# Second block's attention: each head's keys in a 128-partition tile of their own, the other half zero

## The diff under test

The keys of each head get a tile of 128 partitions of their own. The f32 keys (`keys_exact`) lie in `gv`, the fp32r copies (`keys_high`) in two slots of `qkr2` and in two tiles that lie over part of `gk`; `gv` and `gk` are written again later in the layer. In each key tile the half of the other head is zero, so a product over all 128 partitions with the two-head query tile gives the one head's scores. VectorE zeroes four halves ahead of the first projection of each layer, writes the last step of the rotary embedding of each key tile in two halves, and ScalarE copies four key tiles where it copied two.

```diff
+            with ExitStack() as padded:
+                sb("before_padded", [P, GH + 2, SEQ], on=padded)
+                padded_keys = sb("padded_keys", [P, 2, SEQ], F32R, on=padded)
...
+        keys_high = [qkr2[:, NA, :], qkr2[:, NA + 1, :], padded_keys[:, 0, :], padded_keys[:, 1, :]]
+        keys_exact = gv
...
-                        pe.matmul(ps[:, STAT[i], :], qkr2[r:r + 64, t, qb * P:(qb + 1) * P], qkr2[r:r + 64, NA + t, :],
-                                  start=True, stop=False)
+                        pe.matmul(ps[:, STAT[i], :], qkr2[:, t, qb * P:(qb + 1) * P], keys_high[h], start=True, stop=False)
...
-                    pe.matmul(ps[:, ROT[kt % 2], q0:], za[r:r + 64, NA + t, kt * P:(kt + 1) * P], za[r:r + 64, t, q0:],
+                    pe.matmul(ps[:, ROT[kt % 2], q0:], keys_exact[:, h, kt * P:(kt + 1) * P], za[:, t, q0:],
                               start=True, stop=False)
...
-                        order.told(act.activation(qkr2[:, i - 3, :], za[:, i - 3, :], ACT.Copy), qkr2_ready, L, i - 3)
+                        if i - 3 < NA:
+                            order.told(act.activation(qkr2[:, i - 3, :], za[:, i - 3, :], ACT.Copy), qkr2_ready, L, i - 3)
+                        else:
+                            h = 2 * (i - 3 - NA)
+                            order.step(act.activation(keys_high[h], keys_exact[:, h, :], ACT.Copy))
+                            order.told(act.activation(keys_high[h + 1], keys_exact[:, h + 1, :], ACT.Copy), qkr2_ready, L, i - 3)
...
+                for h in range(AH):
+                    r = 64 * (h % 2)
+                    order.step(dve.memset(keys_exact[64 - r:128 - r, h, :], 0.0))
...
-                    order.told(dve.tensor_tensor(z, tb2[:], probs2[:, 2 + i % 2, :], ALU.subtract), rope2_ready, L, i)
+                    if i < NA:
+                        order.told(dve.tensor_tensor(z, tb2[:], probs2[:, 2 + i % 2, :], ALU.subtract), rope2_ready, L, i)
+                        return
+                    for e in range(2):
+                        r = slice(64 * e, 64 * e + 64)
+                        ins = dve.tensor_tensor(keys_exact[r, 2 * (i - NA) + e, :], tb2[r, :], probs2[r, 2 + i % 2, :], ALU.subtract)
+                        if e == 0:
+                            order.step(ins)
+                        else:
+                            order.told(ins, rope2_ready, L, i)
```

More of the change, by code:

```diff
@@ L1121, in scores @@
                 def scores(h, b):
-                    t, r = h // 2, 64 * (h % 2)
+                    t = h // 2
                     if h == 0 and b == 0:
@@ L1140, in scores_turned @@
                 def scores_turned(h, kt):
-                    t, r, n, q0 = h // 2, 64 * (h % 2), h * TB + kt, kt * P
+                    t, n, q0 = h // 2, h * TB + kt, kt * P
                     if n >= 2:
                         pe.wait_ge(E2_ready.sem, E2_ready.at(L, n - 2))
-                    pe.matmul(ps[:, ROT[kt % 2], q0:], za[r:r + 64, NA + t, kt * P:(kt + 1) * P], za[r:r + 64, t, q0:],
+                    pe.matmul(ps[:, ROT[kt % 2], q0:], keys_exact[:, h, kt * P:(kt + 1) * P], za[:, t, q0:],
                               start=True, stop=False)
```

## The computation

```python
def dilated_attention_mixer(aq, ak, av, positions):
    Bn, S, _ = aq.shape
    shp = (Bn, S, ATTN_HEADS, ATTN_HEAD_DIM)          # 1, 512, 4, 64
    q = rotary(aq.reshape(shp).astype(jnp.float32), positions) * (ATTN_HEAD_DIM ** -0.5)
    k = rotary(ak.reshape(shp).astype(jnp.float32), positions)
    v = av.reshape(shp).astype(jnp.float32)
    outs, lses = [], []
    for window, dilation in DILATED_PATTERNS:
        o, lse = dilated_window_attention(q, k, v, window, dilation)
        outs.append(o)
        lses.append(lse)
    wts = jax.nn.softmax(jnp.stack(lses, axis=0), axis=0)
    o = jnp.einsum('pbsh,pbshd->bshd', wts, jnp.stack(outs, axis=0))
    return o.reshape(Bn, S, ATTN_WIDTH_2)
```

## The kernel as it stood

| what | value |
|---|---|
| time, median of 3 | 2535.23 us |
| profiled execution, span | 2531.3 us |
| TensorE busy | 2480.5 us, 98% of the span |
| VectorE, ScalarE busy | 61%, 44% |
| granted TensorE clock | 9 (of 9) in every slice of 40 |
| TensorE idle before L1130, until L1982 has ended | 0.7 us in 2 times |
| TensorE idle before a unit at 1155.17 us, until L2643 has ended | 1.30 us |
| two `scores` products alone, in the chain at 1188.43 us | 0.66 us |
| 24 products of a unit, in the chain at 1182.95 us | 5.48 us |
| two `turned_masked` products, 256 and 128 columns, in the chain at 1250.15 us | 0.18 us |
| VectorE busy in 1200 to 1260 us, each 20 us | 19.30, 19.20, 19.33 us |

### Profiler output for the unedited kernel

One profiled execution on the slowest core, in us unless ns is written; L12 is line 12 of the kernel. 1 busy time (PEld: TensorE's weight loads), 2 busy tenths in 40 slices (PEclk: granted clock), 3 DMA queues, 4 the chain that ended last, 5 costly groups with the idle time before them and its releaser, 6 DMA issues.

```text
span 2531.3 us, 36456 instructions
## 1 busy us (share of the span) xinstructions
PE 2480.5 (98%) x12752; PEld 1976.6 (78%) x12752; DVE 1538.7 (61%) x1998; ACT 1103.5 (44%) x1629; POOL 229.8 (9%) x185
## 2 busy tenths in 40 slices
PE   7999999999999999999999999999999999999998
PEld 6768888887668888887678778888776787788886
DVE  5766755756666746746986554344479865543444
ACT  4655433435654424433485443132334854432323
POOL 1010000000000000004212020000152120200000
PEclk9999999999999999999999999999999999999999
DMA  4203333333113333333220223333222202233333
GB/s 138 75 17 92 92 108 90 93 104 93 59 34 100 96 103 91 100 95 94 59 75 11 67 83 100 90 99 96 79 76 58 76 11 67 83 102 90 99 95 96
DMA packets 384450, 207.99 MB, mean 82 GB/s; under 512 B 9850, under 2 KB 380484, under 8 KB 384340
## 3 DMA queue, kind: packets, MB, share of 16 engines
q1 hardware_dynamic: 381284, 202.79, 27.7%
q0 software_dynamic: 2144, 3.00, 0.5%
q10 hardware_dynamic: 912, 0.77, 0.1%
HBM read 205.27 MB, written 2.10 MB: 82 GB/s over the span
## 4 chain that ended last, share of the span: by engine, by line
PE 86%; DVE 6%; ACT 3%; POOL 2%; issue 2%; DMA 0%; DVEq 0%; SPq 0%; ACTq 0%; POOLq 0%
PE ps L704 63%; PE ps L723 6%; POOL probs L663 2%; PE ps L989 2%; DVE yc L2749 1%; DVE wlo L2300 1%; PE ps L1167 1%; PE ps L1315 1%; ACT whi L1574 1%; PE ps L1049 1%; PE ps L1051 1%; PE ps L1050 1%; PE ps L1145 1%; PE ps L1438 1%; PE ps L1436 1%
## 5 line engine op out<-in xcount | busy, mean ns | idle before, releaser
L1574 ACT ACTIVATE whi<-raw 128x1024 fp32r<-128x1024 f32 (+1 forms) x354 | 395.8, 1118 | 970.1 <-PE ps L704 826.5
L704 PE MATMUL ps<-h_hi,whi 128*128 128x512 f32 x1920 | 760.0, 396 | 2.3 <-DVE za L2643 1.7
L704 PE MATMUL ps<-h_lo,whi 128*128 128x512 f32 x1920 | 748.1, 390 | 0.0
L704 PE MATMUL ps<-h_hi,wlo 128*128 128x512 f32 x1920 | 513.4, 389 | 0.0
L2300 DVE TENSOR_TENSOR wlo<-raw,whi 128x1024 fp32r<-128x1024 f32 (+1 forms) x354 | 466.1, 1318 | 60.8 <-ACT whi L1574 59.8
L704 PEld LDWEIGHTS ps<-h_hi,whi 128*128 128x128 f32 x1920 | 360.6, 188 | 84.0 <-ACT whi L1574 4.4
L704 PEld LDWEIGHTS ps<-h_lo,whi 128*128 128x128 f32 x1920 | 360.7, 188 | 77.8 <-issue 4.3
L704 PEld LDWEIGHTS ps<-h_hi,wlo 128*128 128x128 f32 x1920 | 360.5, 188 | 74.8
L704 PE MATMUL ps<-a_hi,whi 128*128 128x512 f32 x592 | 230.4, 389 | 0.0
L704 PE MATMUL ps<-a_lo,whi 128*128 128x512 f32 x592 | 230.4, 389 | 0.0
L3078 DVE TENSOR_TENSOR cv<-ps,rstd 128x512 f32<-128x512 f32 x80 | 55.3, 692 | 228.6 <-PE ps L704 228.6
(11 more groups left out here) (436 smaller groups left out, 3414.8 us busy)
## 6 DMA issues: line engine op xcount, KB each, us to landing
raw<-in_w_up SPq DMA_DIRECT2D x128, 512.0 KB, 3.8
raw<-in_w_down SPq DMA_DIRECT2D x64, 704.0 KB, 4.6
raw<-in_w_in SPq DMA_DIRECT2D x82, 512.0 KB, 3.8
raw<-in_w_gate SPq DMA_DIRECT2D x40, 512.0 KB, 3.8
raw<-in_w_o SPq DMA_DIRECT2D x16, 512.0 KB, 3.7
raw<-in_w_out SPq DMA_DIRECT2D x16, 512.0 KB, 3.7
xs<-in_x SPq DMA_DIRECT2D x2, 1024.0 KB, 6.6
raw<-in_w_gate SPq DMA_DIRECT2D x8, 256.0 KB, 2.8
```

The source lines that it names most:

```text
L704: return pe.matmul(ps[:, ACC[s], :], w[s][:, k, :], r[:, k, :], start=start, stop=stop)
L1574: act.activation(whi[s][:, 0:kt, :], raw[s][:, 0:kt, :], ACT.Copy).then_inc(w_hi_ready.sem, 1)
```

## On the chip

About level: a run takes 0.2% more time than it did.

The changed kernel takes 2539.68 us (median of 16 runs, 2538.82 to 2540.95), the kernel before 2534.64 us in the runs beside it: 5.04 us more, a ratio of 1.002 with the interval 1.0013 to 1.0027. The profiled execution has a span of 2537.3 us, 6.0 us more than the one before. Of these, 1.66 us stand ahead of everything that was changed: VectorE's first memset of the second block's first layer starts at 1153.08 us and not at 1151.41. So the traces are compared within the layers, by waits and by stretches.

A forecast was written before the change was run, and what follows sets the result against it. TensorE was taken as all but always busy in the attention stage. Per layer, 3.3 us of added work less 2.3 us gained made 1.0 us net, 2.0 us slower over two layers: 2537.2 us, range 2532 to 2542.

The forecast's parts named there:

- memsets: Layer start, VectorE: four memsets of 512 columns are in the chain while TensorE already waits, about 1.9 us per layer.
- halves and copies: Before the first scores: the last key tile's rotary step becomes two of 0.70 us, its copy two of 0.64; 1.3 us.
- the products: Attention stage: whole-array scores gain 4.1 us per layer, less lost overlap and VectorE's waits, leaving 2.3 us per layer.
- a change within 0.2%: Whole kernel: the outcome counted as no change, chance 0.63; faster by more had 0.12, slower by more 0.25.
- Edges of the half array: Attention products: both edges of about 0.2 us go; 0.4 us in eight units with turned products, 0.3 in three with scores alone.
- where the halves had overlapped: At i = 10, 12 and 14: products that ran at once now queue, 0.46 us for two, 1.4 us per layer.
- VectorE, booked at 0.4 us: Attention before i = 12: VectorE is in the chain, so some 0.4 us of the products' gain is lost.
- The strongest way to a slower end: Attention products: edges come from product order, so 6.6 us added work and 2.8 us lost overlap stand alone, 2544.6 us.

## Looking back

### Why the prediction was right in its direction and too small

**The main cause.** The change costs 5.04 us because VectorE's four memsets stand ahead of the first projection of each layer, where TensorE already waits for it: the memsets put alone into the kernel before cost 4.62 us (2538.61 against 2533.99 us), and the changed kernel with its zeros written by ScalarE in its idle time took 2534.63 us, within the noise of the kernel before. The rest of the change nearly pays for itself: with the zeros out of the way the rotary halves and copies delay the first scores by 1.87 us per layer, and the products on the whole array give 1.8 us back.

**The sum.** The forecast, 2537.2 us, was 3.9 us for memsets and 2.7 for halves and copies, less 4.6 for the products, over two layers: 2.0 us. By the traces the changed kernel has 5.4, 2.2 and 3.5 us: 4.1. The remaining 0.9 us of the measured 5.04 is not located; the two traces differ by more than that, 1.66 us, ahead of the changed part. Two of the three terms were out in the same direction, the memsets by 1.5 us and the products by 1.1. The third was out by 1.0 as well, 3.7 us bare and not 2.7, but came to 2.2 because the first layer hides most of it, which is luck. The direction was right as the work and the gain were put in the right places; the range of 2532 to 2542 held the time by its width. The forecast gave most of its chance to a change within 0.2%, and the measured ratio, 1.002 with the interval 1.0013 to 1.0027, lies on that bound.

**Memsets: right place, mis-sized term.** The forecast took the memsets at 1.9 us in each layer. In the first layer TensorE's wait grew from 1.30 to 3.89 us, 2.6 us, since each memset of 0.48 us came with 0.16 us ahead of it (the 0.27 us for 256 columns from which the forecast went would be 2.2 us if doubled for 512, also too little). Behind that wait the granted clock stood at 1.2 GHz for a stretch of 3.4 us, which cost some 1.6 us more and was in no term of the forecast. In the second layer the wait grew by only 1.2 us: before the change VectorE itself waited 1.47 us there for TensorE, and the memsets used that up (VectorE's timeline of the kernel before):

```profile
1848.29 3.08 DVE L2643 TENSOR_TENSOR za<-ps,rstd 128x512 f32<-128x512 f32 x4 [1.47 <-PE ps L801]
```

Waits and clock together are 5.4 us by the traces, of which some 0.3 us had been a wait for the first scores anyway, and 4.4 to 4.6 us by the runs. *TensorE: Matmul & The Clock Gate* of the Trainium skill (section "What's actually happening") says the array's clock is released by activity and falls back when the engine has idled; the trace agrees, with the products behind the idle 3.89 us 0.43 us apart and not 0.23.

**Rotary halves and copies: step missed.** The forecast counted one more half (0.70 us) and one more copy (0.64) for the last key tile, 1.3 us per layer. With the zeros written by ScalarE, TensorE waited 2.20 us for the first scores in each layer, against 0.34 and 0.32 before: 1.87 us. What was left out is the first key tile's second half. VectorE's timeline of the kernel before, then of the changed kernel with the zeros by ScalarE:

```profile
1175.73 1.59 DVE L2705 TENSOR_TENSOR za<-tb,probs 128x512 f32<-128x512 f32 x1
...
1180.21 0.69 DVE L2705 TENSOR_TENSOR za<-tb,probs 128x512 f32<-128x512 f32 x1 [1.19 <-POOL probs L663]
```

```profile
1175.67 3.29 DVE L2724 TENSOR_TENSOR gv<-tb,probs 64x512 f32<-64x512 f32 x2
...
1180.78 1.40 DVE L2724 TENSOR_TENSOR gv<-tb,probs 64x512 f32<-64x512 f32 x2
```

The first key tile's pair runs beside GpSimd's partner products and takes 3.29 us, where one subtraction took 1.59 and the pair after GpSimd's end takes 1.40. The 1.70 us more are larger than the 1.19 us that VectorE had waited for GpSimd ahead of the last tile, so the last tile starts 0.6 us later; its own second half adds 0.7 us and the longer copying 0.5. *SBUF — State Buffer* of the Trainium skill (section "SBUF: two separate sides") says that VectorE's operations with two inputs from SBUF and GpSimd share a port and that one blocks while the other holds it; the 3.29 us beside 1.40 agree. In the changed kernel itself the wait for the first scores grew by only 0.38 us in the first layer, because TensorE came there 4.2 us late, by the longer wait and the lower clock ahead of the projection; in the second layer it grew by 1.83.

**Edges of the half array: right.** That products on 64 rows pay about 0.2 us at each change to and from full products, and that whole-array products do not, was seen in the chain: 0.85 to 0.66 us for turned scores, 0.38 to 0.18 for the maxima products behind them, 0.66 to 0.46 for a pair of `scores` alone. *TensorEngine Tiling (Array Packing)* of the Trainium skill (section "Key Properties") says that a change of tiling mode drains the engine while tiles of one mode run in parallel; the trace agrees with both, the edges of 0.2 us and the lost overlap, 1.50 us and then 0.47 in a row for what took 0.44, 0.23 and 1.02 us together.

**What the products give in the end: over-sized.** The forecast booked 2.3 us per layer. TensorE's timeline from the first scores to the last products of probabilities by values, in the kernel before and then in the changed one, has 1.8 us per layer, 101.70 and 99.93 us (in the second layer 101.71 and 99.93):

```profile
1181.72 0.70 PE L1130 MATMUL ps<-qkr 64*128 64x512 f32 x2 [0.34 <-ACT qkr L1982]
...
1283.42 0.82 PE L1167 MATMUL ps<-probs,vaug 128*128 128x256 f32 x4
```

```profile
1187.97 0.70 PE L1135 MATMUL ps<-qkr 128*128 128x512 f32 x2 [0.72 <-ACT padded_keys L1991]
...
1287.90 0.82 PE L1171 MATMUL ps<-probs,vaug 128*128 128x256 f32 x4
```

Units with turned scores alone gained their 0.4 us each, and those where the halves had overlapped lost under 0.1 us each, as forecast. The missing 0.5 us lies elsewhere. The three units with `scores` alone gained 0.64 us together and not 0.9. And VectorE, booked at 0.4 us, took 0.7: TensorE waits 0.65 us for the row maxima in one unit, and in another a pair of `scores` that begins as the maxima end takes 0.66 us in the chain and not 0.46. Putting the products back to half the array, with all the added work in, took 2543.78 us, which is 4.75 us more than the change; that this is near the 4.6 us of the forecast is luck, as some 1.55 us of it are a lower clock behind the second layer's first scores, which the changed kernel's trace does not have.

**The other side.** The strongest way to a slower end, that the edges come from the order of the products and not from the half array, with 2544.6 us, did not happen: the edges went with the half array.

### What to carry to other kernels

Work that only prepares data, such as zeroing a half tile, costs up to its full time on an engine that TensorE is waiting for (2.6 us in one layer here, 1.2 us in the other, where that engine had a wait of its own to fill); look at what ends TensorE's waits before choosing the engine, and give it to one that idles there (worth 4.4 us here, for four memsets per layer). A whole-array product with a zero half beats a half-array one when it stands between full products (0.4 us per visit); where two halves ran at once it was slightly slower (under 0.1 us per visit). A wait that is lengthened can cost more than its length, when the clock falls behind it (1.6 us here, behind 3.89 us).

### What was not expected of the hardware

- A memset of 64 partitions by 512 took 0.48 us, as one of 128 partitions by 512 does (L2878, 0.48 us), and each of the four had 0.16 us of idle time ahead of it, while the memsets of 128 by 256 that follow stand back to back at 0.27 us. Why is open.
- Waits of nearly the same length were followed by the lower clock or not: 2.16 and 2.26 us were, 2.15, 2.19 and 2.20 us were not. One of those not followed had half products behind it (2.19 us), so the half array alone does not decide it; the length of the wait does not either. What does was not tried, and each of these is a single execution.
